# Two hybrid layers on one core: attention keys in tiles of 72, 72 and 128, a halved top recurrence level, tap sums added on GpSimd, and other banks for the last feed-forward turn

### What does this kernel compute?

```python
def first_block(...):                      # 272 tokens: 16 meta + 256
    o_a = dsa_attention(q, k, v, qi, ki, wi, chunk_ids, topk)   # softmax over selected keys
    y_a = o_a.reshape(B, T, BRANCH_WIDTH) * silu(z_a)
    f = lbh + (1.0 - lbh) * sigmoid(f_b)
    o_b = rms_norm(hgrn2_chunkwise(silu(q_b), 1.0 - f, i_b, log(f)), g)   # causal, chunks of 64
    p = einsum('btnc,ncd->btnd', stack([y_a, o_b * silu(z_b)]), w_branch)
    return x + sum(sigmoid(gates) * p) @ w_out

def implicit_filter(L, ...):
    ...
    k = concatenate([h_fwd, zeros((1, HYENA_W)), h_bwd[:0:-1]], axis=0)
    return k / sum(abs(k), axis=0)          # the tap sums

def second_block(x, ...):
    ...
    y_h = (bidir_fft_conv(z, filt) + hy_bias * z) * x0
    y_a = block_gqa_attention(q, k, v)
    x = x + (g_h * (y_h @ w_br_hyena) + g_a * (y_a @ w_br_attn)) @ w_out
    h2 = rms_norm(x)
    return x + (silu(h2 @ w_ffn_gate) * (h2 @ w_ffn_up)) @ w_ffn_down
```

### What was edited?

Four parts. The first attention's keys are cut at 72 and 144 rather than at 16 and 144: both values and probabilities are turned and multiplied in tiles of 72, 72 and 128, with the meta tile's own buffer gone. At the top recurrence level the matmuls take 64 key columns as weights and write 64 rows, and VectorE copies 64 rows. VectorE adds the absolute taps of the two halves as before, then GpSimd adds the two token tiles, so that the sixteen one-column products become eight. The last feed-forward turn goes to banks 3 and 7, and TensorE waits for ScalarE's copy of them only before it writes those banks. The semaphores k_rstd and yh_done, which nothing uses, are removed, and abs_added is new.

```diff
@@ -26,6 +26,7 @@
 NT = T // P
 META = 16
 TM = META + T
+KEYS = ((0, 72), (72, 72), (144, 128))
 KT = D // P
 W = 512
 EPS = 1e-6
...
@@ -143,8 +144,7 @@
         stage_c = at("stage_c", [37, P], F32, d0 + 42 * KB)
         z = at("z", [P, NT, D], F32, d0)
         sq = at("sq", [P, W], F32, x1_at + 13 * KB)
-        v = at("v", [P, NT, KVA * HD], F32, d0 + 16 * KB)
-        vm = at("vm", [META, KVA * HD], F32, d0 + 20 * KB)
+        v = at("v", [P, len(KEYS), KVA * HD], F32, d0 + 16 * KB)
         fbt = at("fbt", [P, HB, TM], F32, d0 + 21 * KB + 512)
         ib = at("ib", [P, NT, BW], F32, d0 + 30 * KB)
         ibm = at("ibm", [META, BW], F32, d0 + 38 * KB)
...
@@ -452,6 +451,7 @@
 
 
         KEEP = 10
+        HID_LAST = (3, 7)
         LB_AT = 12
         VEC_AT = 8
         META_AT = 6
...
@@ -732,6 +732,9 @@
                 assert steps[0] - first == per_group
             pool.memset(gp["lost"][:, :], 0.0).then_inc(feat_ready, 1)
 
+            pool.wait_ge(abs_added, 1)
+            pool.tensor_tensor(absd[:, 0, 0, :], absd[:, 0, 0, :], absd[:, 0, 1, :], ALU.add).then_inc(abs_added, 1)
+
 
         @block.scalar
         def _(act):
...
@@ -844,8 +847,13 @@
                         if g == 8 * n + 3 + 4 * (u // 2) + FM_COPY + 2 * (u % 2):
                             act.wait_ge(fm_turned, fm_turn(n, u) + 1)
                             first = C_IB if c0 >= C_IB else c0
-                            to, to_m = {C_KA: (ka, kam), C_VA: (v, vm), C_IB: (ib, ibm)}[first]
                             cols = slice(c0 - first + u * P, c0 - first + (u + 1) * P)
+                            if c0 == C_VA:
+                                act.activation(v[0:72, 0:2, cols], ps[2][0:72, 0:2 * P].rearrange("p (b n) -> p b n", n=P),
+                                               ACT.Copy)
+                                act.activation(v[:, 2, cols], ps[2][:, 2 * P:3 * P], ACT.Copy).then_inc(fm_back, 1)
+                                continue
+                            to, to_m = {C_KA: (ka, kam), C_IB: (ib, ibm)}[first]
                             act.activation(to_m[:, cols], ps[2][0:META, 0:P], ACT.Copy)
                             act.activation(to[:, :, cols], ps[2][:, P:P + T].rearrange("p (b n) -> p b n", n=P),
                                            ACT.Copy).then_inc(fm_back, 1)
...
@@ -922,13 +930,13 @@
                 i, r = divmod(g - ATT_AT - 5, 2)
                 if r == 0 and 0 <= i < NT * HA:
                     bank = ATT_BANK[i % 4]
-                    kts = 1 + i // HA
                     act.wait_ge(prob_turned, i + 1)
                     if i >= 2:
                         act.wait_ge(o_prod, i - 1)
-                    keep_bank(pt[0:META, i % 2, 0, :], bank, META)
-                    keep_bank(pt[:, i % 2, 1:1 + kts, :].rearrange("p k n -> p (k n)"), bank, P,
-                              c0=P).then_inc(pt_kept, 1)
+                    ins = keep_bank(pt[0:72, i % 2, 0:2, :].rearrange("p k n -> p (k n)"), bank, 72)
+                    if i >= HA:
+                        ins = keep_bank(pt[:, i % 2, 2, :], bank, P, c0=2 * P)
+                    ins.then_inc(pt_kept, 1)
                 for b in range(NT):
                     if g == ZA_AT + 2 * b:
 
...
@@ -1207,11 +1215,11 @@
                     ins = act.activation(gact[:, b, :], ps[b][:, :], ACT.Sigmoid, scale=rx[:, b:b + 1])
                 ins.then_inc(g_sig, 1)
 
-            def keep_hid(n):
+            def keep_hid(n, banks=(6, 7)):
                 for i in range(2):
                     act.wait_ge(hid_turned, 2 * n + i + 1)
                     ins = act.activation(hid[:, bass.ds(n * 4 + 2 * i, 2), :].rearrange("p k t -> p (k t)"),
-                                         ps[6 + i][:, :], ACT.Copy)
+                                         ps[banks[i]][:, :], ACT.Copy)
                 ins.then_inc(hid_kept, 1)
 
             def ffn(n, first, last=False):
...
@@ -1248,7 +1256,7 @@
             for h in range(8):
                 split_half(Q_DOWN, h)
                 if h == 2:
-                    keep_hid(D_FF // W - 1)
+                    keep_hid(D_FF // W - 1, HID_LAST)
                     act.wait_ge(hid_kept, D_FF // W)
             with act.Fori(0, (FKT // 4 - 3) // 2) as i:
                 for p in range(2):
...
@@ -1557,10 +1565,12 @@
                         dve.wait_ge(level_prod, 2 * (L0 + lev) + c + 1)
                         if lev:
                             n = 2 ** (lev - 1)
+                            rows = P // 2 if lev == LEVELS else P
                             ins = dve.copy_predicated(
-                                half_blocks(attn[:, c, :, :], lev),
-                                half_blocks(masks[:, lev, :], lev).unsqueeze(1).broadcast_to([P, 4, P // 2 // n, n]),
-                                ps[6 + c][:, 0:2 * P].rearrange("p (h k n) -> p h k n", h=4, n=n))
+                                half_blocks(attn[0:rows, c, :, :], lev),
+                                half_blocks(masks[0:rows, lev, :], lev).unsqueeze(1).broadcast_to(
+                                    [rows, 4, P // 2 // n, n]),
+                                ps[6 + c][0:rows, 0:2 * P].rearrange("p (h k n) -> p h k n", h=4, n=n))
                         else:
                             ins = dve.copy_predicated(attn[:, c, :, :],
                                                       masks[:, lev, :].unsqueeze(1).broadcast_to([P, 4, P]),
...
@@ -1807,7 +1817,8 @@
                                 dve.tensor_copy(f_n[:, 0:1], ones[:, :]).then_inc(f_taps, 1)
                 if g == SUM_AT:
                     dve.wait_ge(f_abs, 4)
-                    link(dve.tensor_tensor(absd[:, 0, :, :], absd[:, 0, :, :], absd[:, 1, :, :], ALU.add))
+                    dve.tensor_tensor(absd[:, 0, :, :], absd[:, 0, :, :], absd[:, 1, :, :], ALU.add).then_inc(abs_added, 1)
+                    dve.wait_ge(abs_added, 1)
                 if g == SUM_AT + 2:
                     link(dve.tensor_tensor(absd[:, 1, :, :], taps[:, 0, :, :], taps[:, 1, :, :], ALU.add))
                 if g == SUM_AT + 4:
...
@@ -2179,6 +2190,11 @@
                             if c0 == C_IB and u == 0:
                                 pe.wait_ge(o_kept, NT * HA)
                             src = (ibt if c0 >= C_IB else kvt)[:, t % FM_SLOTS, :]
+                            if c0 == C_VA:
+                                for b, (k, n_k) in enumerate(KEYS):
+                                    ins = pe.transpose(ps[2][0:n_k, b * P:(b + 1) * P], src[:, k:k + n_k], ident[:, :])
+                                ins.then_inc(fm_turned, 1)
+                                continue
                             pe.transpose(ps[2][0:META, 0:P], src[:, 0:META], ident[:, :])
                             for b in range(NT):
                                 ins = pe.transpose(ps[2][:, (b + 1) * P:(b + 2) * P],
...
@@ -2285,18 +2301,15 @@
                     cols = slice((h // 2) * HD, (h // 2) * HD + HD)
                     pe.wait_ge(pt_kept, i + 1)
                     dst = ps[ATT_BANK[i % 4]][:, W - HD:W]
-                    pe.matmul(dst, pt[0:META, i % 2, 0, :], vm[:, cols], start=True, stop=False)
-                    for k in range(b + 1):
-                        ins = pe.matmul(dst, pt[:, i % 2, 1 + k, :], v[:, k, cols], start=False, stop=(k == b))
+                    for k, (_k0, n_k) in enumerate(KEYS[0:2 + b]):
+                        ins = pe.matmul(dst, pt[0:n_k, i % 2, k, :], v[0:n_k, k, cols], start=(k == 0), stop=(k == 1 + b))
                     ins.then_inc(o_prod, 1)
                 i, r = divmod(g - ATT_AT - 3, 2)
                 if r == 0 and 0 <= i < NT * HA:
                     bank = ps[ATT_BANK[i % 4]]
                     pe.wait_ge(prob_ready, i + 1)
-                    pe.transpose(bank[0:META, 0:P], prob[:, i % 2, 0:META], ident[:, :])
-                    for k in range(i // HA + 1):
-                        ins = pe.transpose(bank[:, (k + 1) * P:(k + 2) * P],
-                                           prob[:, i % 2, META + k * P:META + (k + 1) * P], ident[:, :])
+                    for k, (k0, n_k) in enumerate(KEYS[0:2 + i // HA]):
+                        ins = pe.transpose(bank[0:n_k, k * P:(k + 1) * P], prob[:, i % 2, k0:k0 + n_k], ident[:, :])
                     ins.then_inc(prob_turned, 1)
                 i, r = divmod(g - ATT_AT, 2)
                 if r == 0 and 0 <= i < NT * HA:
...
@@ -2341,8 +2354,9 @@
                         for i in range(4):
                             cols = slice(c * P, (c + 1) * P)
                             if lev:
-                                ins = pe.matmul(ps[6 + c][:, i * (P // 2):(i + 1) * (P // 2)].rearrange(
-                                    "p (k n) -> p k n", n=2 ** (lev - 1)), kl[:, i, cols],
+                                rows = P // 2 if lev == LEVELS else P
```

(20 more changed lines are left out.)

### What did one profiled run look like?

One profiled execution on the slowest core, in us unless ns is written; L12 is line 12 of the kernel. 1 busy time (PEld: TensorE's weight loads), 2 busy tenths in 40 slices (PEclk: granted clock), 3 DMA queues, 4 the chain that ended last, 5 costly groups with the idle time before them and its releaser, 6 DMA issues.

```text
span 2265.8 us, 27795 instructions
## 1 busy us (share of the span) xinstructions
PE 2243.4 (99%) x10668; PEld 1830.2 (81%) x10668; DVE 1330.9 (59%) x1727; ACT 1007.8 (44%) x1347; POOL 361.0 (16%) x456
## 2 busy tenths in 40 slices
PE   9999999999999999999999999999999999999999
PEld 7787779988878777788777888888888888878887
DVE  5977556968575554756566555554544454444454
ACT  6445544243444435555433344445444444444443
POOL 4878788810000000000000000000000000000000
PEclk9999999999999999999999999999999999999999
DMA  8555646344456644554525655555555555555553
GB/s 270 178 170 159 188 155 193 123 154 162 148 191 206 220 146 133 179 171 147 178 98 172 212 185 180 187 184 186 185 186 185 185 185 185 185 183 188 185 185 130
DMA packets 196225, 398.97 MB, mean 176 GB/s; under 512 B 9704, under 2 KB 35571, under 8 KB 190609
## 3 DMA queue, kind: packets, MB, share of 16 engines
q1 hardware_dynamic: 191216, 386.56, 51.5%
q0 software_dynamic: 2848, 7.66, 1.3%
q10 hardware_dynamic: 2064, 3.42, 0.5%
HBM read 395.51 MB, written 2.10 MB: 175 GB/s over the span
## 4 chain that ended last, share of the span: by engine, by line
PE 91%; DVE 6%; ACT 2%; issue 1%; ACTq 0%; DVEq 0%
PE ps L2078 26%; PE ps L2080 26%; PE ps L2079 26%; DVE w_lo L1280 2%; PE ps L2161 2%; PE ps L2162 2%; PE ps L2163 2%; PE ps L2344 1%; PE ps L2109 1%; PE ps L2642 1%; PE ps L2628 1%; PE ps L2500 1%; ACT sqj L861 1%; ACT w_hi L758 0%; PE ps L2688 0%
## 5 line engine op out<-in xcount | busy, mean ns | idle before, releaser
L1280 DVE TENSOR_TENSOR w_lo<-raw,w_hi 128x1024 fp32r<-128x1024 f32 x720 | 889.9, 1246 | 702.4 <-ACT w_hi L758 698.0
L758 ACT ACTIVATE w_hi<-raw 128x1024 fp32r<-128x1024 f32 x720 | 751.2, 1057 | 676.9 <-PE ps L2080 627.2
L2078 PE MATMUL ps<-w_hi,h_hi 128*128 128x512 f32 x1408 | 568.7, 404 | 6.9 <-DVE w_lo L1280 6.8
L2080 PE MATMUL ps<-w_hi,h_lo 128*128 128x512 f32 x1408 | 556.4, 395 | 0.0
L2079 PE MATMUL ps<-w_lo,h_hi 128*128 128x512 f32 x1408 | 554.5, 394 | 0.0
L2078 PEld LDWEIGHTS ps<-w_hi,h_hi 128*128 128x128 f32 x1408 | 266.1, 189 | 70.7 <-issue 9.0
L2080 PEld LDWEIGHTS ps<-w_hi,h_lo 128*128 128x128 f32 x1408 | 265.4, 188 | 62.1
L2079 PEld LDWEIGHTS ps<-w_lo,h_hi 128*128 128x128 f32 x1408 | 265.9, 189 | 58.7 <-issue 1.4
L2078 PE MATMUL ps<-w_hi,x1t 128*128 128x512 f32 x672 | 272.5, 405 | 5.2 <-DVE w_lo L1280 5.2
L2079 PE MATMUL ps<-w_lo,x1t 128*128 128x512 f32 x672 | 266.6, 397 | 0.0
L2080 PE MATMUL ps<-w_hi,x1t 128*128 128x512 f32 x672 | 266.1, 396 | 0.0
(11 more groups left out here) (454 smaller groups left out, 2328.8 us busy)
## 6 DMA issues: line engine op xcount, KB each, us to landing
raw<-w_in SPq DMA_DIRECT2D x163, 1024.0 KB, 5.3
raw<-w_ffn_gate SPq DMA_DIRECT2D x44, 1024.0 KB, 5.2
raw<-w_ffn_up SPq DMA_DIRECT2D x44, 1024.0 KB, 5.2
raw<-w_ffn_down SPq DMA_DIRECT2D x44, 1024.0 KB, 4.8
raw<-w_out SPq DMA_DIRECT2D x32, 1024.0 KB, 5.1
raw<-w_branch SPq DMA_DIRECT2D x16, 1024.0 KB, 5.0
raw<-w_br_hyena SPq DMA_DIRECT2D x8, 1024.0 KB, 5.0
raw<-w_br_attn SPq DMA_DIRECT2D x8, 1024.0 KB, 5.0
```

The costliest lines, as they stand in the source:

```text
L758: act.activation(w_hi[:, h % 4, :, 0:width], raw[:, h // 2, 2 * (h % 2):2 * (h % 2) + 2, 0:width], ACT.Copy).then_inc(split_hi, 1)
L1280: dve.tensor_tensor(w_lo[:, h % 4, :, 0:width], raw[:, h // 2, 2 * (h % 2):2 * (h % 2) + 2, 0:width], w_hi[:, h % 4, :, 0:width].bitcast(F ...
L2078: pe.matmul(dst, hi, w_h, start=first, stop=False)
L2080: return pe.matmul(dst, lo, w_h, start=False, stop=last)
```

### How long did it take before?

| | |
|---|---|
| time, median of 3 | 2265.32 us (2264.97 to 2265.67) |
| the profiled execution | 2267.46 us, span 2265.8 us |
| TensorE matmul busy | 2243.4 us, 99% of the span, 10668 instructions |
| weight load busy | 1830.2 us, 81% |
| VectorE busy | 1330.9 us, 59% |
| ScalarE busy | 1007.8 us, 44% |
| GpSimd busy | 361.0 us, 16%, none of it after the first fifth |
| mean granted TensorE clock | 0.997 |
| chain that ended last | TensorE 91%, VectorE 6%, ScalarE 2% |

### What did the forecast say?

TensorE was taken to bound the kernel everywhere, busy 2243.4 of 2265.8 us. Terms 2.9 + 2.0 + 0.7 + 1.2 = 6.8 us gave 2258.5 us; the forecast was 2258.8 us, range 2257.2 to 2262.6.

### Did it help?

| | before | after |
|---|---|---|
| time, median of 5 | 2265.32 us (2264.57 to 2266.80) | 2255.60 us (2252.73 to 2258.88) |
| span of the profiled execution | 2265.8 us | 2253.6 us |
| TensorE matmul busy | 2243.4 us, 10668 instructions | 2232.4 us, 10652 |

The profiled pair of executions shows 12.2 us.

What follows compares the result with a forecast made beforehand.

Steps and rivals of the forecast that it cites:

- The step that failed: the first attention: First attention: matmuls, transposes and columns keep their counts; only ScalarE, off the path, saves a copy; nothing gained.
- Top recurrence level: Top level of the recurrence: 32 instructions load 64 weight columns rather than 128, an estimated 0.04 us saved each, 1.2 us.
- Last feed-forward turn: Last feed-forward turn: its banks aren't written by the next product, so the 0.74 us wait for ScalarE's copy goes, 0.7 us.
- Tap sums: One-column products of absolute taps: thirty-two instructions taking 4.72 us become sixteen taking about 1.8 us, 2.9 us saved.
- GpSimd's add: Add ahead of the sums: about 15 us before TensorE needs it, 384-column adds take 1.1 to 1.4 us; it hides.
- the clock behind them: Ten weight matmuls after the sums: the shorter burst should end before the clock falls, giving back 2.0 us.

### Why was the prediction wrong: the attention's tiles were not worth nothing?

The kernel went from 2265.32 to 2255.60 us, 9.7 us, where 6.5 us and no time under 2257.2 were forecast.

**The step that failed: the first attention.** The prediction held that it keeps its numbers of matmuls, transposes and columns, and that so nothing is gained on TensorE. The counts were right; the conclusion was not. This is the largest single gain, about 6 us, and the main cause of the miss. Before, a value product over 16 key rows stood between weight products and value products over all 128 rows. At each of the two passages, to 16 rows and back, the trace shows about 0.19 us more between starts than between equal neighbours, 0.38 us for each of sixteen groups (eight heads, two token tiles). With tiles of 72 rows those passages are gone: a head's group of six instructions takes 0.58 us instead of 0.87, one of nine 0.91 instead of 1.21, so both lose the same 0.3 us, and the product ahead of it takes 0.23 instead of 0.32. Undoing only the tiles raised the changed kernel from 2255.60 to 2261.04 us. That it is the passage, and not the shortness of the tile of 16 or ScalarE's saved copy, is shown by tiles of 64 and 80 keys: the same count of matmuls as 72 and 72, and the old 0.88 and 1.21 us back, 2259.94 us in all. A tile of 16 or of 64 rows thus pays, and one of 72 doesn't. The probability turns have no part in it: turns of 16, 64 and 72 columns start the next instruction 0.11 us later alike. The Trainium skill, page TensorEngine Tiling (Array Packing), section Key Properties, has the rule: changing the tiling mode, not just the tile, drains the engine. The traces agree for the value products, if the mode follows the number of rows, with about 0.19 us for each passage; the turns do not show it.

**Top recurrence level: right.** Forecast 1.2 us from half the weight columns. Each of the two bursts of sixteen instructions takes 1.07 us instead of 1.70, and 0.09 us more pass ahead of it and 0.02 behind: 0.5 us each, about 1.0 us.

**Last feed-forward turn: right, somewhat small.** Forecast 0.7 us from the wait for ScalarE; 0.98 us measured from the turn to the next product (1.77 to 0.79). Behind the wait of 0.74 us the product could only start at the turn's end; without it, it starts 0.25 us ahead of that end, as the trace models it.

**Tap sums: right in the traced pair, but most of it is not paid in every execution, and GpSimd's add is not hidden.** Forecast 4.9 us, of which 2.9 for the sums and 2.0 for the clock behind them. In the pair of traces it is 4.97: from the first sum to the first spectrum product 9.53 us before and 4.56 after. At full clock, though, the old sums take 3.49 us and the new 1.70: only 1.8 us belong to the halved count. The other 3.2 us are the granted clock at 1.2 GHz, and they come and go. With the thirty-two instructions the clock fell within the sums in the trace of before, only behind them with the attention's tiles alone changed (1.6 us lost), and not at all in the kernel before with GpSimd's feature work cut. With sixteen it stayed at 2.4 GHz there in all five traces. The term was read from a single execution as if every one paid it. The prediction also held that GpSimd's add of the token tiles hides. It is done long before TensorE needs its sums, but while it runs, for 3.44 us, VectorE's two w_lo take 4.57 us instead of 2.36, and TensorE, which waits for them, loses 1.3 us. Changing only the tap sums took 2263.96 us, against 2265.72 for the kernel before on the same chip.

**Not in the sum: VectorE beside GpSimd.** The traced pair differs by 4.7 us near 200 us, by a wait of 2.83 us for VectorE and the low clock behind it, which of these two only the trace of before has; at the recurrence the changed kernel loses 3.2 us of what the parts give, by waits for VectorE of 1.23 and 1.56 us and low clock behind the second. Neither stands in the pair with GpSimd's feature work cut: in the kernel before, VectorE's multiplications of 64 columns take 0.84 and 1.03 us near 200 us, and 0.21 with the feature work cut. That cut took before to 2255.92 us and after to 2246.52, and left a gain of 9.4 us without these waits. The Trainium skill, page SBUF — State Buffer, section SBUF: two separate sides, says that a VectorE instruction with two SBUF inputs and a GpSimd instruction that reads SBUF lock a shared pair of ports against each other for the whole instruction; the multiplications have two SBUF inputs, and the traces agree (0.21 to 1.03 us). The feature work's own loads went with it, so this cut does not part the two. GpSimd's add ahead of the tap sums has no load of its own, and VectorE's w_lo are slowed beside it too, 4.57 us against 2.36.

**What stays open.** Attention 6.0, sums 1.8, top level 1.0 and last turn 1.0, less 1.3 at GpSimd's add, are 8.5 us of the measured 9.7; the rest is up to 3.2 us of clock, and the waits, which fall at other places in each trace. How often the clock falls at the old sums over many executions wasn't measured. Why the recurrence's products of 64 weight columns pay at their passage (0.09 us ahead) and the turns of 16 and 64 columns don't is open as well.

### What carries over to other kernels?

Look at the shape of each matmul's neighbours, not only at counts and columns: a product over 16 or 64 rows set between full ones cost about 0.19 us at each of its two passages here, and sixteen of them 6 us of TensorE that shows as busy. Cutting 144 keys as 72 and 72 instead of 16 and 128 does the same work in the same number of instructions without it. Work that is moved to an idle GpSimd is not free because it ends in time: the add of 3.44 us slowed VectorE, and TensorE lost by it 1.3 of the 1.8 us that the halved sums gave at full clock. And before a fall of the clock or a wait in one trace is put into a sum, ask whether it stands at that place in another execution.

### What did the runs show of the hardware?

The passage between products of 16 and of 128 rows has no idle row: TensorE reads 99% busy before and after, and only the distance of starts shows it (0.41 us for two instructions of 16 rows, 0.22 for two of 72). A short load has its own gain beside it: 132 to 138 ns for 64 weight columns against 192 for 128, and 0.067 against 0.106 us an instruction in the bursts of the recurrence's top level, so that sixteen in a row gain 0.63 us against 0.11 around them. GpSimd's feature work in the first 450 us, which is on no chain that the page of the profile shows, costs 9 us of 2265 with its loads; in the changed kernel's pair of traces most of this is waits of TensorE for VectorE and low clock behind one of them. In the kernel before, 3.2 us of the traced pair's difference are the clock at the tap sums.
